# Entering each stage of a transformer trunk token tile by token tile, with the router's passes split the same way and the start's loads reordered

**Profile.** The page is one execution under the profiler, slowest core; times in us unless marked ns, Lnnn a source line. Parts: engine busy times, 40 slices in busy tenths (PEclk is TensorE's granted clock), DMA queues, the critical chain, the costliest instruction groups (busy, mean ns, idle before and its releaser), DMA issues.

```text
span 1152.2 us, 19397 instructions
## 1 busy us (share of the span) xinstructions
PE 1109.9 (96%) x6922; PEld 971.8 (84%) x6922; DVE 872.3 (76%) x1051; ACT 721.4 (63%) x965; POOL 37.4 (3%) x31
## 2 busy tenths in 40 slices
PE   7999999989999998999999989999999999999994
PEld 6989999979999996999989967778787878787773
DVE  5975885754544456566785868999999999999995
ACT  4467664454444445356665457787887878787874
POOL 0200000000000000200000010000000000000000
PEclk9999999999999999999999999999999999999997
DMA  9955445555555656745445469999999999999950
GB/s 292 252 173 157 140 148 188 183 154 184 189 166 166 218 188 185 212 145 180 134 139 188 149 251 372 347 354 359 339 381 331 386 327 378 333 382 338 380 187 39
DMA packets 139338, 276.95 MB, mean 240 GB/s; under 512 B 26584, under 2 KB 26896, under 8 KB 139280
## 3 DMA queue, kind: packets, MB, share of 16 engines
q1 hardware_dynamic: 136832, 267.26, 69.5%
q0 software_dynamic: 2448, 8.91, 2.1%
HBM read 274.04 MB, written 2.10 MB: 240 GB/s over the span
## 4 chain that ended last, share of the span: by engine, by line
PE 81%; DVE 10%; ACT 5%; issue 3%; DMA 1%; DVEq 0%; SPq 0%; ACTq 0%
PE ps L1285 25%; PE ps L1287 25%; PE ps L1286 25%; DVE w_lo L788 4%; ACT w_hi L475 2%; DVE h L1159 1%; PE ps L1398 1%; DVE gates L799 1%; PE ps L1541 1%; DMA h<-in_x_dram 1%; PE ps L1426 1%; PE ps L1372 1%; PE ps L1530 1%; PE ps L1606 1%; ACT p_t L607 1%
## 5 line engine op out<-in xcount | busy, mean ns | idle before, releaser
L788 DVE TENSOR_TENSOR w_lo<-raw,w_hi 128x1024 fp32r<-128x1024 f32 x304 | 367.2, 1223 | 176.8 <-ACT w_hi L475 173.4
L475 ACT ACTIVATE w_hi<-raw 128x1024 fp32r<-128x1024 f32 x304 | 318.0, 1060 | 219.9 <-PE ps L1287 210.3
L1285 PE MATMUL ps<-xh,w_hi 128*128 128x256 f32 x1024 | 292.6, 286 | 0.1
L1286 PE MATMUL ps<-xl,w_hi 128*128 128x256 f32 x1024 | 289.9, 283 | 0.0
L1287 PE MATMUL ps<-xh,w_lo 128*128 128x256 f32 x1024 | 289.8, 283 | 0.0
L788 DVE TENSOR_TENSOR w_lo<-mix,w_hi 128x1024 fp32r<-128x1024 f32 x192 | 231.4, 1220 | 16.8 <-ACT w_hi L475 10.7
L475 ACT ACTIVATE w_hi<-mix 128x1024 fp32r<-128x1024 f32 x192 | 203.6, 1060 | 51.9 <-PE ps L1287 51.8
L1285 PE MATMUL ps<-w_hi,xh 128*128 128x512 f32 x512 | 204.1, 399 | 5.1 <-DVE w_lo L788 4.2
L1287 PE MATMUL ps<-w_hi,xl 128*128 128x512 f32 x512 | 199.7, 390 | 0.0
L1286 PE MATMUL ps<-w_lo,xh 128*128 128x512 f32 x512 | 199.7, 390 | 0.0
L1285 PEld LDWEIGHTS ps<-xh,w_hi 128*128 128x128 f32 x1024 | 196.6, 192 | 3.0 <-issue 2.1
(11 more groups left out here) (210 smaller groups left out, 1073.7 us busy)
## 6 DMA issues: line engine op xcount, KB each, us to landing
mix<-in_moe_w_gu_dram SPq DMA_DIRECT2D x112, 512.0 KB, 6.7
raw<-in_w_in_dram SPq DMA_DIRECT2D x96, 512.0 KB, 4.3
raw<-in_moe_w_gu_dram SPq DMA_DIRECT2D x80, 512.0 KB, 5.8
mix<-in_moe_w_down_dram SPq DMA_DIRECT2D x80, 512.0 KB, 5.1
raw<-in_ffn_w_gu_dram SPq DMA_DIRECT2D x48, 512.0 KB, 4.0
raw<-in_w_branch_dram SPq DMA_DIRECT2D x24, 512.0 KB, 3.4
raw<-in_ffn_w_down_dram SPq DMA_DIRECT2D x24, 512.0 KB, 4.7
raw<-in_w_out_dram SPq DMA_DIRECT2D x16, 512.0 KB, 3.5
```

The costliest lines, as they stand in the source:

```text
L475: act.activation(w_hi[:, u % RH, :], src, ACT.Copy).then_inc(hi_done, 1)
L788: dve.tensor_tensor(w_lo[:, u % RH, :], place(u)[0], w_hi[:, u % RH, :].bitcast(F32), ALU.subtract).then_inc(lo_done, 1)
L1285: mm(dst, ah, bh, start=first, stop=False, skip_group_check=True)
L1286: mm(dst, ah, bl, start=False, stop=False, skip_group_check=True)
```

**Starting point.**

| what | value |
|---|---|
| time, median of 3 runs | 1154.01 us (1153.83 to 1156.06) |
| the profiled execution | 1153.94 us, its span 1152.2 us |
| TensorE matmuls busy | 1109.9 us (96%) |
| VectorE busy | 872.3 us (76%) |
| ScalarE busy | 721.4 us (63%) |
| share of the chain of waits on TensorE, VectorE, ScalarE | 81%, 10%, 5% |
| 235 to 247 us (mixer to dense): TensorE busy, granted clock | 8.15 of 12 us, 0.86 |
| 446 to 458 us (dense to second mixer): the same | 8.11 of 12 us, 0.86 |
| 677 to 690 us (second mixer to router): the same | 10.21 of 13 us, 0.87 |
| one split of a weight unit: ScalarE, VectorE | 1.06 us, 1.23 us |
| start of one split to start of the next, VectorE, in the dense stage's last units | 2.72 us (442.37, 445.09) |
| last matmul of the second mixer ends | 679.17 us (678.78 + 0.39) |
| first expert matmul begins | 699.84 us |

**Task.**

```python
def reference(x, ...):
    h = x
    for l in range(2):
        xn = rms_norm(h, norm_mix_g[l])
        h = h + hybrid_mixer(xn, ...)        # proj = xn @ w_in + b_in, three branches, merged @ w_out
        xn = rms_norm(h, norm_ffn_g[l])
        if l % 2 == 0:
            h = h + swiglu(xn, ffn_w_gu[0], ffn_w_down[0])      # (silu(g) * u) @ w_down
        else:
            h = h + moe_swiglu(xn, router_w[0], moe_w_gu[0], moe_w_down[0])
    return rms_norm(h, final_g)

def moe_swiglu(x, w_router, w_gu, w_down):
    logits = x @ w_router                                 # 8 experts
    top_v, top_i = lax.top_k(logits, 2)
    comb = one_hot(top_i) weighted by softmax(top_v)
    return sum over e of comb[:, e:e + 1] * swiglu(x, w_gu[e], w_down[e])
```

**Change tried.**

- The last four weight units of each mixer and of the dense stage are now used for token tile 0 first and then, all four again, for tile 1. Tile 0's residual, norm and transposes stand inside the second pass; the number of matmuls stays the same.
- The first four weight units of each stage are used for tile 0 first, with tile 1's transposes between them, and then for tile 1. All four stay held during that time. In the dense stage the first gate and up groups now come out with tokens on partitions, so their product needs eight transposes and a split of its own (turn_product, turned_hi, turned_lo).
- The router works per tile: logits with the tokens as the stationary operand, the two highest, the positions and the gathering. The weights of the experts for each token and the count are computed after the first gathering.
- At the start, the queue waits for tile 0 of x before it issues weights, and the vectors, constants and router weights are issued behind five weight units where they stood behind three.

```diff
-                        if l == 0 and k == 3:
+                        if l == 0 and k == 5:
...
             sp.dma_start(h[:, 1, :], x[0, P:2 * P, :]).then_inc(x_in[1], 16)
+            sp.wait_ge(x_in[0], 16)
...
+            def enter(n, B):
+                norm_table(n)
+                norm(n, 0)
+                hi(B, 0)
+                norm_hi(n, 0, 0)
+                hi(B, 1)
+                norm_hi(n, 0, 1)
+                hi(B, 2)
+                norm(n, 1)
+                hi(B, 3)
+                for b in range(2):
+                    norm_hi(n, 1, b)
...
+            def turned_hi():
+                for t in range(TT):
+                    act.wait_ge(ft_ps, t + 1)
+                    act.activation(yh[:, 0:4, P * t:P * t + P], ps[:, 4 + t, :].rearrange("p (c s) -> p c s", c=4),
+                                   ACT.Copy).then_inc(ah_ok, 1)
...
+            def enter(n, B):
+                add_acc(n, B, 0)
+                norm(n, 0)
+                lo(B, 0)
+                norm_lo(n, 0, 0)
+                add_acc(n, B, 1)
+                lo(B, 1)
+                norm_lo(n, 0, 1)
+                lo(B, 2)
+                norm(n, 1)
+                lo(B, 3)
+                for b in range(2):
+                    norm_lo(n, 1, b)
...
                 if p == 0:
+                    dve.memset(small[:, 80:152], 0.0)
                     dve.memset(g_t[:, :, :].bitcast(F32), 0.0)
                     dve.tensor_copy(token_id[:, :, :], cst[:, C_TOK:C_TOK + 2 * TT].rearrange("p (t a) -> p t a", t=TT))\
                         .then_inc(token_ok, 1)
                     link(dve.memset(gt_t[:, :].bitcast(F32), 0.0))
+                    add_acc(3, BASE_MOE, 0)
+                    norm(3, 0)
+                    rows_turned(0)
+                    add_acc(3, BASE_MOE, 1)
+                    lo(B, 0)
+                    norm(3, 1)
+                    top_two(0)
+                    rows_turned(1)
+                    slot_table(0)
                     dve.wait_ge(hnh_ok, 2)
                     dve.tensor_tensor(ylf[:, D:2 * D], gflat[:, D:2 * D], yhf[:, D:2 * D].bitcast(F32),
                                       ALU.subtract).then_inc(hnl_dve, 1)
+                    top_two(1)
+                    dve.tensor_tensor(wtop[:, :, 1:2], top8[:, :, 1:2], top8[:, :, 0:1], ALU.subtract).then_inc(lg_d, 1)
+                    slot_table(1)
+                    lo(B, 1)
+                    lo(B, 2)
...
+            def rows_turned(t):
+                dve.wait_ge(xt_ps, 4 * 3 + 2 * t + 2)
+                dve.tensor_copy(xt_3d[:, 4:8, P * t:P * t + P], ps[:, 5 + 2 * t, :].rearrange("p (c s) -> p c s", c=4))\
+                    .then_inc(xt_d, 1)
+            def top_two(t):
+                number = cst[:, C_I8:C_I8 + E]
+                dve.wait_ge(lg_ps, t + 1)
+                link(dve.tensor_copy(logit[:, t, :], ps[:, t, 0:E]))
+                link(dve.max(top8[:, t, :], logit[:, t, :]))
+                link(dve.max_index(idx[:, t, :], top8[:, t, :], logit[:, t, :]))
+                link(dve.tensor_copy(idxf[:, t, 0:2], idx[:, t, 0:2]))
+                link(dve.tensor_scalar(oh2[:, t, :], number, idxf[:, t, 1:2], None, ALU.is_equal))
+                dve.scalar_tensor_tensor(out=mask[:, t, 0:E], in0=number, scalar=idxf[:, t, 0:1], in1=oh2[:, t, :],
+                                         op0=ALU.is_equal, op1=ALU.add).then_inc(mask_ok, 1)
+            def slot_table(t):
+                dve.wait_ge(pos_ps, t + 1)
+                link(dve.tensor_copy(pos[:, t, 0:E], ps[:, 3, E * t:E * t + E]))
+                dve.tensor_scalar(g_t[:, 2 * t, :], cst[:, C_IOTA:C_IOTA + FIRST_SLOTS], pos[:, t, 0:1], mask[:, t, 0:1],
+                                  ALU.is_equal, ALU.mult).then_inc(g_ok if t else g_first, 1)
...
+            def tile_wide(base, k, a_h, a_l, t, first, last, i=0, per=0):
+                wh, wl = split(base, k, i, per)
+                for half in range(2):
+                    ins = mm3(ps[:, 4 + 2 * t + half, :], a_h[:, P * t:P * t + P], a_l[:, P * t:P * t + P],
+                              wh[:, 512 * half:512 * half + 512], wl[:, 512 * half:512 * half + 512],
+                              first=first, last=last)
+                return ins
             def unit_wide(base, k, a_h, a_l, tiles, first, last, i=0, per=0):
                 for t in range(tiles):
+                    ins = tile_wide(base, k, a_h, a_l, t, first, last, i, per)
                 ins.then_inc(unit_used, 1)
+            def last_wide(base, k, a_h, a_l, n, ready):
+                for t in range(TT):
+                    for j in range(4):
+                        if t == 0 and j % 2 == 0:
+                            pe.wait_ge(ready[0], ready[1] + j // 2)
+                        ins = tile_wide(base, k + j, a_h[:, j, :], a_l[:, j, :], t, False, j == 3)
+                        if t == 0 and j == 3:
+                            ins.then_inc(acc_first, 1)
+                        if t == 1:
+                            ins.then_inc(unit_used, 1)
+                        if t == 1 and j == 2:
+                            turn(n, 0, 0)
+                turn(n, 0, 1)
...
+            def turn(n, t, b):
+                pe.wait_ge(normed, 2 * (TT * n + t) + b + 1)
+                for c in range(4):
+                    ins = pe.transpose(ps[:, 4 + 2 * t + b, P * c:P * c + P], hn[:, t, P * (4 * b + c):P * (4 * b + c) + P], ident)
+                ins.then_inc(xt_ps, 1)
+            def first_tokens(n, base, bank):
+                for r in range(4):
+                    pe.wait_ge(xl_ok, 4 * n + r // 2 + 1)
+                    unit_tokens_tile(base, r, r, bank, 0)
+                    if r == (2 if n else 1):
+                        for b in range(2):
+                            turn(n, 1, b)
+                for r in range(4):
+                    pe.wait_ge(xl_ok, 4 * n + 2 + r // 2 + 1)
+                    unit_tokens_tile(base, r, r, bank + 1, 1)
...
+            def unit_tokens_tile(base, k, r, bank, t):
+                wh, wl = split(base, k)
+                for kk in range(2):
+                    c = 2 * r + kk
+                    ins = mm3(ps[:, bank, :], xh[:, c, P * t:P * t + P], xl[:, c, P * t:P * t + P],
+                              wh[:, 512 * kk:512 * kk + 512], wl[:, 512 * kk:512 * kk + 512],
+                              first=(c == 0), last=(c == KC - 1))
+                if t == TT - 1:
+                    ins.then_inc(unit_used, 1)
...
             def mixer(l):
                 B = BASE_MIX[l]
-                norm(2 * l)
                 if l == 0:
+                    keep_warm(8)
+                    for b in range(2):
+                        turn(0, 0, b)
                     keep_warm(6)
-                for k in range(U_MIX):
+                else:
+                    pe.wait_ge(prod_ok, 2 * FF_STEPS)
+                first_tokens(2 * l, B, 0)
+                for k in range(4, U_MIX - 4):
...
+                first_tokens(1, B, 0)
+                for k in range(4, 8):
+                    unit_tokens(B, k, k - 4, 2)
+                def turn_product():
+                    for t in range(TT):
+                        pe.wait_ge(prod_ok, t + 1)
+                        for m in range(4):
+                            ins = pe.transpose(ps[:, 4 + t, P * m:P * m + P], prod_t[:, 512 * t + P * m:512 * t + P * m + P],
+                                               ident)
+                        ins.then_inc(ft_ps, 1)
...
+                last_wide(B, U_FF - 4, yh[:, BC:2 * BC, :], yl[:, BC:2 * BC, :], 2, (al_ok, 2 * FF_STEPS - 1))
...
+                last_wide(B, U_MIX - 4, xh[:, 4:8, :], xl[:, 4:8, :], 2 * l + 1, (ml_ok, 4 * l + 3))
...
+            def logits(t):
+                pe.wait_ge(xt_a, t + 1)
+                pe.wait_ge(xt_d, t + 1)
+                for c in range(KC):
+                    ins = mm(ps[:, t, 0:E], xt_3d[:, c, P * t:P * t + P], rw[:, c, :], start=(c == 0), stop=(c == KC - 1))
+                ins.then_inc(lg_ps, 1)
+            def positions(t):
+                pe.wait_ge(mask_ok, t + 1)
+                mm(ps[:, 3, E * t:E * t + E], tri, mask[:, t, 0:E], start=True, stop=True).then_inc(pos_ps, 1)
+            def first_rows(t):
+                for half in range(2):
+                    o = D * t + 512 * half
+                    mm(ps[:, 6 + half, :], g_lhs[t], yhf[:, o:o + 512], start=(t == 0), stop=False)
+                    ins = mm(ps[:, 6 + half, :], g_lhs[t], ylf[:, o:o + 512], start=False, stop=(t == TT - 1))
+                    if t == TT - 1:
+                        ins.then_inc(gr_ps, 1)
             def route():
                 pe.wait_ge(rw_in, 16)
-                for c in range(KC):
-                    if c % 2 == 0:
-                        pe.wait_ge(xt_a if c < KC // 2 else xt_d, (c % (KC // 2)) // 2 + 1)
-                    ins = mm(ps[0:E, 0, 0:SEQ], rw[:, c, :], xt_full[:, SEQ * c:SEQ * c + SEQ],
```

(102 more changed lines are left out.)

204 lines of the change are left out of this document (94 added, 110 removed).

**Estimate beforehand.** TensorE was taken to set the time nearly everywhere, waiting for a serial chain where the change acts. Gains of 2.5 + 1.5 + 4.7 + 3 = 11.7 us took 1154.0 to 1142.3 us, range 1136.5 to 1148.5.

**Effect.** The edit hardly moved the run time (-0.36%).

The changed kernel takes 1150.42 us (median of 10 runs, 1148.09 to 1151.44) against 1154.75 us before (10 runs, 1151.88 to 1156.60). The ratio is 0.9964, 95% interval 0.9955 to 0.9972: faster by 4.2 us, where I had forecast 11.7. The profiled execution took 1151.36 us.

What follows compares the result with a forecast made beforehand.

Steps and rivals of the forecast that it cites:

- the router's term: Router after the second mixer: first expert matmul about 16 us after the mixer's end instead of 20.7, 4.7 us gained.
- The start's term: Kernel start: weights held back and tile 0 first, first weight matmul at about 12.5 instead of 15.53, 3 us gained.
- The borders' terms: Gains of 1.5 us at the mixer-to-dense border and 2.5 us at the dense-to-mixer border.
- The mechanism: At the borders, tile 1's second pass, 5.4 us, covers most of tile 0's chain.
- The term that was mis-sized: At the borders, TensorE still stalls about 2.5 us while VectorE adds tile 1 and splits weight units.
- The rival that I named: Five border passes stall on VectorE, delayed weight loads cost 3 us, ending at 1157 us; slower given 0.04.

**Why the prediction came out too high on the gain.**

The forecast was 11.7 us gained (1154.0 to 1142.3) and the kernel gained 4.2 (1150.42 against 1154.75 us, ratio 0.9964, 0.9955 to 0.9972). The direction was right, the size was wrong and the time lies outside the range of 1136.5 to 1148.5. The main cause is the router: it was forecast to take 4.7 us less and takes longer. With the third border and the router alone put back, the kernel takes 1146.94 us (ratio 0.9927), faster than with them.

By the two traces, in us gained: start -2.4, mixer-to-dense border 4.2, dense stage -1.0, dense-to-mixer border 4.1, rest of the second mixer -0.6, router -3.5, expert loop -0.5, and 2.3 at the end that the change does not aim at. They add up to 2.6. The profiled runs lie closer together than the medians, which are 4.3 us apart.

**The step that failed: the router's term.** I forecast the first expert matmul 16 us after the second mixer's last matmul, where it had been 20.7. It came 22.2 us after (674.88 to 697.09), and the first scatter matmul 35.3 us after where it had been 31.8. The forecast named what would remain (tile 1's top two, slots and gathering) and gave the 16 us without a sum; neither TensorE's clock nor GpSimd stands in it. Two things were missing, and each was shown by itself:

- TensorE's clock. Behind tile 0's logits (16 matmuls of 8 columns, 1.92 us) and eight transposes of the identity the engine sat idle for 0.75 us. At the next transposes, at 680 us, the granted clock fell to 0.50 and stayed there until 697, over a second wait of 2.48 us and all the work behind it: tile 1's logits took 3.55 us instead of 1.92, and the gathering and the transposes of rows about twice their time. Where the second wait was taken away (by holding GpSimd's subtraction back, told below) the clock fell at the same transposes and stayed low until 693, so it falls without that wait too. With more transposes of the identity in both gaps the clock stayed at 1.00, and the first expert matmul came 18.4 us after the mixer.

  The low clock is no accident of one execution: all four profiles of kernels with the new router and no added transposes show 0.50 under tile 1's logits (3.50 to 3.56 us) and for 6 us or more behind them, though in one of them (the start put back) it fell only at 684 us, behind the second wait. The mean granted clock over the whole kernel was 0.987 to 0.989 in all ten runs of the changed kernel and 0.993 to 0.995 in all five with the old router put back. The kernel before lost it in its router for less long, 0.53 from 683 to 684 us and back at 1.00 from 687, while its logits ran. The Trainium skill (TensorE: Matmul & The Clock Gate, "What's actually happening") has the array's clock throttled by default and released by activity. The traces agree as far as the filled gaps kept 1.00. They do not show a fall after each idle time: with the old router put back the clock stayed at 1.00 over 2.58 us without a matmul. What decides when it falls and when it comes back, no run here shows.
- VectorE held by GpSimd. GpSimd's subtraction for tile 0's rows (2.36 us) used to run beside the setting-up of a table that nobody waited for. In the changed order it runs beside tile 0's top two, and a cast of 0.17 us took 2.66 us, until the subtraction was over. With the subtraction held back until the mask, the cast took 0.21 us and the first expert matmul came 19.8 us after the mixer. The kernel before had the sign of it in its trace, in these two lines,

```profile
684.72 2.37 POOL L445 TENSOR_TENSOR yl<-gates,yh 128x1024 fp32r<-128x1024 f32 x1
...
686.26 0.86 DVE L1169 CAST token_id<-cst 128x4 fp32r<-128x4 f32 x1
```

  where a cast of 128x4 numbers takes 0.86 us and ends 0.03 us after GpSimd. The Trainium skill (SBUF — State Buffer, "SBUF: two separate sides") calls the port pair of VectorE and GpSimd an exclusive lock held for the whole instruction, with the loser fully blocked, where VectorE's operation has two SBUF inputs or runs in a two-port mode. The trace agrees on the blocking: the cast ended at 683.64, GpSimd at 683.60, and a copy that read PSUM was not held (0.69 us beside GpSimd). Which of the two began first can't be read here, as GpSimd's spans are rough.

With both repaired it is 16.8 us, near the 16 that I forecast, and the kernel takes 1146.28 us. So the two side effects, which were not counted at all, make up nearly all of the miss at that matmul; as the 16 had no sum behind it, part of the agreement may be luck. Nor was that matmul the place to read the gain. Even with both repaired the first scatter matmul comes only 1.6 us sooner after the mixer than before, 30.2 instead of 31.8, and the kernel's time is not clearly under that with the old router put back (1146.94 us). What is left after the first matmul is a third wait: the weights per token were moved behind the gathering, ScalarE waits for them (2.60 us) before it splits the fourth expert unit at 700.74, hardly earlier than in the old order (701.10), and TensorE waits 1.67 us at 703.11. That wait stood in every kernel with the new router (1.49 to 1.99 us); no run takes it away by itself.

**The start's term has the wrong sign.** I forecast 3 us gained from an earlier first weight matmul, about 12.5 us. It came at 13.00 instead of 15.53, and at the fifth weight unit the kernel was 2.4 us behind. I read the gain at the first matmul instead of at the end of the stage. The first four units took 16.0 us where they took 11.0, made up of: matmuls 0.43 us apart instead of 0.23 for the first eleven (about 2.2 us; TensorE had been idle 0.96 us just before), tile 1's transposes between them (1.0 us), and 1.67 us of waiting for the fourth unit, whose split ScalarE's program has behind tile 1's splits, though ScalarE was idle for 4.96 us ahead of them. With the whole start as before the kernel took 1148.89 us. With only the loads as before it took 1152.86 us, so the loads' new order gains about 1.7 us (with intervals that just touch) and the computing's new order loses about 3.8. How the 3.8 us divide among the three parts is read from one trace and was not tried. In one of the profiled runs, that with more transposes in the router, the first matmuls ran at the full rate after 1.10 us of idle time, and the four units took 14.3 us. So the low pace there is not certain in each execution, and the idle time just before does not explain it.

**The borders' terms were too small.** I forecast 1.5 and 2.5 us. From the fifth weight unit to the second silu of the dense stage the kernel goes from 2.4 us behind to 1.8 us ahead, 4.2 us gained; from the last silu to the second mixer's Fourier matmul from 0.8 to 4.9 us ahead, 4.1 us. The first border was longer than I took it: the mixer's last matmul had ended at 237.84, not about 238.9, and the next weight matmul came at 244.97, so 7.1 us without a weight matmul instead of 6. The mechanism was as forecast: tile 0's addition, norm and transposes run under tile 1's second pass. The term that was mis-sized is what remains: I took 2.5 us of waits for VectorE at each border, and TensorE waits 0.9 us for w_lo, most of it (0.76 us at the first, 0.75 at the second) for the second unit's. And a term was left out, TensorE's clock again. Over these borders, 235 to 247 and 446 to 458 us, it was 0.86 in the kernel before and is 1.00 now. From the traces before and after, at the first of them, tile 1's transposes and the wait:

```profile
242.87 1.97 PE L1346 MATMUL ps<-cst,gates 128*128 128x128 f32 x8 [0.20 <-DVE gates L799]
...
243.79 0.47 PE L1358 MATMUL ps<-w_hi,xh 128*128 128x512 f32 x1 [0.76 <-DVE w_lo L825]
...
246.98 1.03 PE L1443 MATMUL ps<-cst,gates 128*128 128x128 f32 x8
```

The eight transposes took 1.97 us and take 1.03. No run puts these two borders back, so what the clock is worth there, and the 4.2 and 4.1 us, are read from the traces alone. The dense stage in between gives back 1.0 us over its steps, of which no run shows the cause.

**The rival that I named** (a stall at each pass because four units are held, and 3 us lost by the delayed loads, 1157 us) did not come true as such: the second passes themselves ran without a wait for a weight unit, and the new order of loads gained time.

**A part that is not the change's idea.** Between the last addition to h and the next VectorE instruction the kernel before waits 2.97 us for nothing that the profile shows, and the changed one 0.66 us, as do all six of the kernels run beside it. From the traces before and after:

```profile
1144.31 0.06 DVE L1275 MEMSET small<- 128x1 f32 x1 [2.97 <-issue]
...
1141.71 0.06 DVE L1347 MEMSET small<- 128x1 f32 x1 [0.66 <-DVE h L1221]
```

That is 2.3 us of the traces' difference of 2.6; its cause stays open. If it holds in each execution, about half of the 4.2 us measured comes from it, and that the direction came out as clearly as it did was partly luck.

**What to carry to other kernels.**

Splitting a serial chain by tiles hides it only where the engine that it runs under stays busy: count the idle gaps that the split makes, and reckon also with the matmuls behind them at the lower clock (here 3.55 us for logits of 1.92). Before moving small VectorE operations, list what GpSimd does at the new time; an operation of 0.17 us can last as long as GpSimd's instruction. Read a gain where the engines are busy again, not at the first matmul: of 3.9 us there, 1.6 were left at the first scatter. Judge an earlier first matmul by when the stage ends, and look in each engine's program at what stands ahead of the next weight split.

**What the hardware showed that I had not expected.**

- A VectorE operation that reads SBUF lasted until GpSimd's tensor operation was over, in these places among others: the cast of 128x2 (2.66 against 0.17 us), the write of g_t (1.66 against 0.31 us), the cast of 128x4 (0.86 us in the kernel before and 1.31 us with the old router put back, each time ending 0.03 us after GpSimd), and in the first mixer an operation on 128x16 numbers, by the timeline of the changed kernel:

```profile
35.53 0.18 DVE L895 TENSOR_TENSOR small<-small 128x16 f32<-128x16 f32 x1
35.72 1.85 POOL L431 TENSOR_TENSOR mix<-mix,cst 128x768 f32<-128x768 f32 x1 [23.65 <-DMA mix<-in_na_rpb_dram]
35.74 1.87 DVE L896 TENSOR_TENSOR small<-small 128x16 f32<-128x16 f32 x1
```

  It goes the other way too: in the kernel with the old router put back the same operation of GpSimd, 1.85 us here, took 2.89 us from 470.72 in the second mixer, where VectorE's split of a weight unit had begun at 470.65 and ran to 471.88.

- At the start the profile of the changed kernel shows a granted clock of 1.00 while the matmuls (128x512) are 0.43 us apart until 17.44 us and 0.23 us after, the pace of the lower level and then of the upper one. Inside the router the record and the pace agree (0.50, and 0.43 us apart). Of the start one should go by the distance of the matmuls.
- Two repairs that were each worth 3.8 and 2.4 us at one place of the path gave 5.4 together at that place.
